# Matmuls of a constant block ahead of and behind the sums of each norm, in a two-block transformer on one core

**Profiler page.** The page is one execution under the profiler, slowest core; times in us unless marked ns, Lnnn a source line. Parts: engine busy times, 40 slices in busy tenths (PEclk is TensorE's granted clock), DMA queues, the critical chain, the costliest instruction groups (busy, mean ns, idle before and its releaser), DMA issues.

```text
span 3221.9 us, 47690 instructions
## 1 busy us (share of the span) xinstructions
PE 2935.3 (91%) x18444; PEld 2633.6 (82%) x18444; DVE 1701.1 (53%) x2287; ACT 1283.5 (40%) x1584; POOL 0.5 (0%) x7
## 2 busy tenths in 40 slices
PE   4999997899998999997997799898888989978898
PEld 3888886688886888886996799798868979977898
DVE  5554455455323553455237555665666656557664
ACT  5443334433223432334232444444434444444443
POOL 0000000000000000000000000000000000000000
PEclk8999998999999999998998899999898989989899
DMA  5454451155322453453340355565324646641464
GB/s 186 144 163 144 132 162 61 53 157 163 98 91 79 143 159 103 137 164 114 94 137 20 105 176 184 166 183 180 108 63 138 181 146 180 186 124 53 131 182 131
DMA packets 428460, 428.43 MB, mean 133 GB/s; under 512 B 16032, under 2 KB 426912, under 8 KB 428192
## 3 DMA queue, kind: packets, MB, share of 16 engines
q1 hardware_dynamic: 424736, 422.63, 43.1%
q10 hardware_dynamic: 3584, 3.90, 0.4%
HBM read 425.43 MB, written 1.05 MB: 132 GB/s over the span
## 4 chain that ended last, share of the span: by engine, by line
PE 86%; DVE 6%; ACT 4%; issue 2%; DMA 1%; ACTq 0%; DVEq 0%; SPq 0%
PE ps L779 72%; PE ps L767 4%; PE ps L753 3%; DVE rstd L850 1%; PE ps L859 1%; PE ps L862 1%; PE ps L1124 1%; DVE w_lo L587 1%; ACT w_hi L581 1%; ACT u_hi L877 1%; DMA raw<-in_w_mod 1%; PE ps L1008 1%; PE ps L1112 1%; DVE h L948 1%; ACT tmp L877 1%
## 5 line engine op out<-in xcount | busy, mean ns | idle before, releaser
L587 DVE TENSOR_TENSOR w_lo<-raw,w_hi 128x1024 fp32r<-128x1024 f32 (+1 forms) x816 | 973.8, 1203 | 1167.7 <-ACT w_hi L581 1151.6
L779 PE MATMUL ps<-u_hi,w_hi 128*128 128x256 f32 (+1 forms) x3648 | 1184.7, 325 | 116.5 <-DVE u_lo L926 50.9
L581 ACT ACTIVATE w_hi<-raw 128x1024 fp32r<-128x1024 f32 (+1 forms) x816 | 837.7, 1038 | 1128.3 <-PE ps L779 1038.2
L779 PE MATMUL ps<-u_lo,w_hi 128*128 128x256 f32 (+1 forms) x3648 | 1173.7, 322 | 0.0
L779 PE MATMUL ps<-u_hi,w_lo 128*128 128x256 f32 (+1 forms) x3648 | 1173.6, 322 | 0.0
L779 PEld LDWEIGHTS ps<-u_hi,w_hi 128*128 128x128 f32 x3648 | 708.8, 194 | 182.9 <-issue 53.1
L779 PEld LDWEIGHTS ps<-u_hi,w_lo 128*128 128x128 f32 x3648 | 708.9, 194 | 48.7
L779 PEld LDWEIGHTS ps<-u_lo,w_hi 128*128 128x128 f32 x3648 | 710.2, 195 | 44.8
L779 PE MATMUL ps<-g_hi,w_hi 128*128 128x256 f32 (+1 forms) x1408 | 451.4, 321 | 0.0
L779 PE MATMUL ps<-g_hi,w_lo 128*128 128x256 f32 (+1 forms) x1408 | 451.2, 320 | 0.0
L779 PE MATMUL ps<-g_lo,w_hi 128*128 128x256 f32 (+1 forms) x1408 | 451.2, 320 | 0.0
(11 more groups left out here) (222 smaller groups left out, 2041.1 us busy)
## 6 DMA issues: line engine op xcount, KB each, us to landing
raw<-in_ffn_w_in SPq DMA_DIRECT2D x176, 512.0 KB, 3.5
raw<-in_w_mod SPq DMA_DIRECT2D x144, 512.0 KB, 4.5
raw<-in_ff_w_gate SPq DMA_DIRECT2D x88, 512.0 KB, 4.0
raw<-in_ff_w_up SPq DMA_DIRECT2D x88, 512.0 KB, 4.2
raw<-in_ffn_w_out SPq DMA_DIRECT2D x64, 512.0 KB, 3.4
raw<-in_ff_w_down SPq DMA_DIRECT2D x64, 512.0 KB, 4.0
raw<-in_ret_w_in SPq DMA_DIRECT2D x48, 512.0 KB, 3.7
raw<-in_w_in SPq DMA_DIRECT2D x40, 512.0 KB, 3.7
```

The costliest lines, as they stand in the source:

```text
L581: act.activation(w_hi[:, slot, 0:cols], raw[:, slot, 0:cols], ACT.Copy).then_inc(hi_ready, 1)
L587: dve.tensor_tensor(w_lo[:, slot, 0:cols], raw[:, slot, 0:cols], w_hi[:, slot, 0:cols].bitcast(f32), ALU.subtract).then_inc(lo_ready, 1)
L779: ins = pe.matmul(out, w[:, slot, cols], a, start=begins and k == 0 and n == 0, stop=final and k == kt - 1 and n == 2)
```

**Old kernel.**

| what | value |
|---|---|
| median of 3 runs | 3224.37 us (3221.47 to 3224.98) |
| span of the profiled execution | 3221.9 us |
| PE busy | 2935.3 us, 18444 matmul records |
| DVE busy | 1701.1 us |
| ACT busy | 1283.5 us |
| mean DMA rate | 133 GB/s |

**Task.**

```python
def _rmsnorm(h, g):
    h32 = h.astype(jnp.float32)
    y = h32 * lax.rsqrt(jnp.mean(h32 * h32, axis=-1, keepdims=True) + NORM_EPS)
    return (y * g.astype(jnp.float32)).astype(h.dtype)

def _ffn_half(h, g, shift, scale, gate, w_in, w_out):
    a, b = jnp.split(_modnorm(h, g, shift, scale) @ w_in, 2, axis=-1)
    return h + 0.5 * gate * ((jax.nn.silu(a) * b) @ w_out)
...
def second_block(...):
    for l in range(DEPTH):
        f = _swiglu(_rmsnorm_2(h, ff1_norm_pre[l]), ff1_w_gate[l], ff1_w_up[l], ff1_w_down[l])
        h = h + 0.5 * _rmsnorm_2(f, ff1_norm_post[l])
        m = _hybrid_mixer(_rmsnorm_2(h, mix_norm_pre[l]), ...)
        h = h + _rmsnorm_2(m, mix_norm_post[l])
        f = _swiglu(_rmsnorm_2(h, ff2_norm_pre[l]), ff2_w_gate[l], ff2_w_up[l], ff2_w_down[l])
        h = h + 0.5 * _rmsnorm_2(f, ff2_norm_post[l])
```

**Patch.**

`pe_stats` gains two runs of matmuls, `pe_idle_turns`: `ones` by the 128 columns of `ones`, in float32, into bank 7. Inside `pe_stats` one run stands behind the wait for `rows_turned` and ahead of the wait for `sums_ready`, the other behind the last sum. The runs are 12 and 30 matmuls long for norms over 512 tokens (1 to 5), 10 and 28 for norms 9, 13, 15 and 19, and 10 and 16 for norms 6, 7, 10, 11, 16 and 17. The four norms inside a product have none. That is 518 matmuls in all, 1036 records. Nothing reads what they write: bank 7 is used for retention's rotations and in the mixer, and written again there before it is read.

```diff
+IDLE_TURNS = {NTOK: (12, 30), SEQ: (10, 16)}
+IDLE_TURNS_POST = (10, 28)
...
-                    stats(SEQ, "gemm", half=True), Stage("post", {"post": DT, "px": DT}, gain=post)]
+                    stats(SEQ, "gemm", half=True, to_post=True), Stage("post", {"post": DT, "px": DT}, gain=post)]
...
-                        pe_stats(pe, stats(g.tokens, "gemm"), t)
+                        pe_stats(pe, stats(g.tokens, "gemm"), t, fill=False)
...
+        def pe_idle_turns(pe, count):
+
+            for _ in range(count):
+                pe.matmul(ps[:, 7, 0:P], ones[:, :], ones[:, :], start=True, stop=True)
+
-        def pe_stats(pe, g, t):
+        def pe_stats(pe, g, t, fill=True):
             n, more = g.more["tokens"], g.more["source"] != "gemm"
             sums, squares = (t["sum"] + 2, t["sq"] + 4) if more else (t["sum"], t["sq"])
             if begun(t["rider"]):
                 pe.wait_ge(rows_turned, t["rider"])
+            before, after = (IDLE_TURNS_POST if g.more.get("to_post") else IDLE_TURNS[n]) if fill else (0, 0)
+            pe_idle_turns(pe, before)
             pe.wait_ge(sums_ready, sums)
             for i in range(2):
                 pe.matmul(ps[:, STAT, 0:n], ones[:, :], acc[:, i, 0:n], start=i == 0, stop=False)
...
             ins.then_inc(stat_ready, 1)
+            pe_idle_turns(pe, after)
```

More of the change, by code:

```diff
@@ L225, in in_turn, with stats @@
         return lambda it, pair, k0, kt: rows(w)[:, k0:k0 + kt, bass.ds(it * 2 * UCOLS + pair * UCOLS + first, UCOLS)]
-    def stats(tokens, source, half=False):
+    def stats(tokens, source, half=False, to_post=False):
         c = {"stat": 1} if source == "gemm" else {"stat": 1, "sq": 4, "sum": 2}
-        return Stage("stats", c, tokens=tokens, source=source, half=half)
+        return Stage("stats", c, tokens=tokens, source=source, half=half, to_post=to_post)
     def rider_cols(i, piece, tile=0):
```

**Outcome.** Change in run time: +0.2%.

The changed kernel takes **3232.05 us** (median of 16 runs, 3226.89 to 3235.51); the kernel before, run beside it, took 3224.87 (16 runs, 3221.3 to 3229.5). The ratio is 1.002, with a 95% interval of 1.0013 to 1.0028. So the time rose by about 6.5 us, somewhere between 4 and 9, or 0.2%. Of the 16 runs three lie near 3227 and thirteen between 3231 and 3236; the profiled execution (3231.09 us) is one of the thirteen.

The account below looks back on a forecast made before the run. PE was taken as the bound, with 86% of the path to the end. Losses of +7.6 and +4.0 and gains of -8.1 sum to +3.5 us on the median of 3224.4: 3228 us, range 3220 to 3234.

Parts of the forecast that it names:

- within 0.2%: Whole kernel: time not told from no change, about 0.2% (6.4 us) either way; chance 0.73.
- slower: Whole kernel: time over 3230.8 us; chance 0.20.
- The loss behind the turned rows: Ahead of norms 1, 2 and 5: added matmuls start after the last turn, at half clock, delaying the sums; +7.6 us.
- The loss at norms 7, 13 and 19: Sums right behind a product, already at full clock: ten added matmuls only delay them; +4.0 us together.
- The gain in the gaps: Norms 3, 4, 9, 11, 15, 17: added matmuls fit PE's wait for added squares, sums run at full clock; -0.6 to -1.3 each.
- Norms 10 and 16: 38 matmuls in a row leave 2.8 us empty ahead of the sums; half of a 1.8 us gain taken, -0.9 each.
- Behind the sums: nothing: Rows between the last sum and the product: no delay and no gain, 0 us.
- as it does now: Product starts: clock falls during the spaced first tiles, so the run behind them starts at half clock, unchanged.
- The first rival: Clock holds through the spaced tiles: nine starts win up to 11.6 us, total -9.9 us, 3214.5; chance 0.08.
- the reason given for preferring the median: Base of the forecast: the profiled execution's 3221.9 us lie 2.5 below the median, at the runs' low end.
- the second rival: Added matmuls don't wake or hold the clock, at any norm: +25 to +40 us, 3249 to 3264; chance 0.09.

Follow-up runs that it names:

- the fastest kernel: Kernel before plus rows ahead of the turned-rows wait, rows reaching the first tile and matmuls between tiles, without rows that only cost: 3196.73 us, ratio 0.9908.
- gaps only: Changed kernel with rows ahead only where PE waits for added squares, and behind the sums only at norms 9 and 15: 3218.86 us, 0.9983 of the kernel before.

**Why the prediction was right, and where it wasn't.**

The forecast was 3228.0 us with 3220 to 3234 and "within 0.2%" as the likeliest. The median, 3232.05, lies in the range, and the ratio of 1.002 at the edge between "within" and "slower"; the measured rise, 6.5 us, is about twice the forecast 3.5, whose value lies just under the interval of 4 to 9. That the total came so near is in part luck: the starts (+5.7) and the mixer (-2.9) stand at nothing in the sum and partly cancel.

- **The loss behind the turned rows held.** +7.5 us for +7.6 (9.7 by the second profiles, so the near agreement is partly chance), for the reason given: the wait ends last, the row stands behind it, and it runs at half clock (0.54 at norm 2). Moved ahead of the wait and made longer, the same idea brought -7.0.
- **The loss at norms 7, 13 and 19 held.** +3.8 for +4.0. With those rows left out, the three norms cost what they did before.
- **The gain in the gaps held.** -6.1 for -6.3 at six norms; norm 4 gave 0.82 where 0.9 was forecast, norm 15 gave 0.98 where 1.1 was.
- **Norms 10 and 16 were taken too high.** -0.4 for -1.8. Half of the full gain was a choice between two ends; the row of 38 takes 8.65 us, 2.7 us stay empty, and the clock falls in them: the sums run at 0.57.

```profile
2259.54 8.65 PE L857 MATMUL ps<-ones 128*128 128x128 f32 x76
...
2270.93 2.07 PE L868 MATMUL ps<-acc,ones 128*128 128x256 f32 x4 [2.74 <-DVE acc L829]
...
2270.94:2274.45 3.51, 3.51 (x10) 2.91 (x11) 0.00 (x0) 0.60 (x2) 0.00 (x0) 0.57 0.02 5
```

- **"Behind the sums: nothing" is the step that failed.** It is the term of the sum that was mis-sized: forecast 0; measured about +4 us (1 to 7) by the kernel with these rows alone, whose starts are 5.5 and 4.5 us longer in its two profiles. In the changed kernel itself the starts came to +5.7 in the first pair of profiles and +0.3 in the second. The mechanism of the step was right (the clock falls among the spaced tiles, and the run starts at half), but the conclusion "as it does now" wasn't. Holding the clock up to the tiles makes it fall later, and what counts is how much of the half clock lies in the run, 2.0 us before at norm 4 and 4.8 after. I had priced a gain that doesn't come, and not asked when the next fall would come instead. The first rival, that the clock holds through the spaced tiles, had the opposite sign; in the changed kernel it came true only at norm 6 (0.0 in place of 2.3 us), where the tiles come 0.98 us apart.
- **Some lines of the working were wrong.** The profiled execution's 3221.9 us are its span. What a run takes is about 1.9 us more than its span in every case here, so that execution stands at about 3223.8, not 2.5 but under 1 us below the median. The forecast doesn't hang on it, but the reason given for preferring the median does. The other reason, that the clock changes at other moments in each execution, holds at norms 1 to 5 at most, as two profiles of a kernel show. The shortest gap that a row of 16 stands in is not norm 6's 4.54 us but that of norms 10 and 16, 4.29; the row's 3.5 us fit in that too. The nine starts add up to 21.7 us at half clock, not about 23. And the terms of the second rival (15.6, 4.0, twice 5 and three times 4.9) come to over 44 us, more than the +25 to +40 that it was given; the added matmuls do bring the clock up, so nothing hangs on it.
- **Not in the sum:** the first layer's mixer, which the change doesn't touch, took 2.9 us less, in the changed kernel's second profile and in the fastest kernel as well. A fall of the clock in the middle of it lasted shorter:

```profile
2311.80:2321.60 9.80, 9.80 (x87) 9.80 (x85) 9.69 (x25) 2.52 (x7) 0.00 (x0) 1.00 0.12 40
2321.80:2331.80 10.00, 10.00 (x48) 10.00 (x48) 7.53 (x22) 7.44 (x12) 0.00 (x0) 0.50 0.52 168
```

```profile
2321.80:2331.90 10.10, 10.10 (x90) 10.10 (x88) 9.58 (x24) 3.18 (x8) 0.00 (x0) 1.00 0.07 25
2332.10:2338.70 6.60, 6.60 (x32) 6.60 (x32) 5.22 (x8) 6.26 (x9) 0.00 (x0) 0.50 0.36 107
```

The first pair is the kernel before, the second the changed one. Half clock lasts 10.2 us there before and 6.8 after.

**What stays open.** Why a start has just this much half clock. The pattern repeats from execution to execution and changes with every edit ahead of it, also where the edit adds nothing at the start itself (gaps only: 32.3 us against 21.7). I could not derive from the rows of the kernel before which pattern an edit falls into; of the +5.7 us of the first pair of profiles, the part at norms 3 and 4 (+3.7) is what the rows behind the sums explain as far as shown (in the second pair it is +0.4), and the rest may be of this kind. Nor was the fall in the mixer tried.

**What to carry to other kernels.**

Matmuls that keep the clock up pay only in time that PE would have waited: put them *ahead* of the wait that ends last, never behind it, and leave them out where no gap is. Read the granted clock not as a mean but by place: half clock in a stretch that another engine paces is free, and a row of matmuls that only postpones the fall into the stretch where PE is the bound is worse than none (about 4 us here). If a product starts with spaced tiles, fill up to the first and, where the tiles come 2 us apart, between them too, or leave its start alone. And profile a kernel more than once before a few us at one place are put down to an edit.

**What the runs showed of the hardware.**

- In the kernel without matmuls between the tiles, each product was entered at full clock with no gap ahead. Tiles 1.96 us apart, with pauses of 0.9 to 1.35 us, lost the clock at norms 1, 4 and 5 and kept it at norm 3; tiles 0.8 to 1.1 us apart, with pauses of 0.2 to 0.5 us, kept it at all five norms. In the changed kernel, with idle time of 0.7 to 2.2 us ahead of the first tile, tiles of the second kind lost it at four of the five (all but norm 6).
- In the mixer it fell in a stretch in which PE was busy throughout (9.80 of 9.80 us at 1.00, then 10.00 of 10.00 at 0.50); what ran in the last 3.2 us up to the fall were matmuls of eight columns each, 0.11 us apart. "Busy" on the page doesn't mean that the clock stays.
- Matmuls of a block of ones, read by nobody, raise and hold the clock: 0.54 over the row at norm 2, 1.00 behind it, and 1.00 over the whole row of 30 at norm 4.
- The pattern of rises and falls is only in part drawn anew in each execution: from norm 3 on, two executions of the kernel before had the same half-clock times at eight starts, to 0.1 us; two of the changed kernel had them only from norm 6 on, and differed by up to 5.3 us at norms 1 to 5.
